# A decoder step on one core: the input projection streamed twice in 14 column pieces, tile 0 first, and the sample tile's page loads and due times moved

## The chip, the cores and the metric

The kernel runs on 1 core of one Trainium2 chip. The metric is the device time of one execution in microseconds (us). TensorE is called PE here, VectorE DVE, ScalarE ACT, GpSimd POOL and SyncE SP; PE's weight loads have a row of their own, PEld.

## The reference, cut to what matters

All of it is f32. 1024 prompt tokens are 8 tiles of 128 rows (tiles 0 to 7), and 8 sequences with 4 new tokens each are the sample tile (tile 8, 32 rows).

```python
h = rms_norm(x) @ w_in                       # 1024 -> 3400 columns
qa, ka, va, qi, ki, wi, qr, kr, vr, gr = split(h); rope on qa, ka, qi, ki, qr, kr
sc = sum_heads wi * relu(qi . ki)            # indexer over the causal keys
sel = top_k(sc, 256); att = softmax(qa . ka[sel]) @ va[sel]
ret = retention(qr, kr, vr, state) * silu(gr)   # the state runs on from tile to tile
h1 = x + concat(att, ret) @ w_out
n = rms_norm(h1); s = (n @ w_q) . sub_keys   # 8 heads, top 16 of 128 x 128 experts each
y = sum over 128 experts of gate * gelu(u[eid] . n) * v[eid]
out = rms_norm(h1 + y)
```

The sample tile does the same against a paged cache of 2048 tokens per sequence (indexer keys, keys and values, each in 8 gathers of pages) and needs no top 256 of its own tile but one over 2080 columns.

## The kernel before

The order of nearly all work is one list, `schedule`, that `make_schedule` (L347) writes before the program is built. Every engine walks through this list and issues its part of each entry, in order, so an engine that waits at an entry holds up all its later ones.

**Projection.** The list begins with nine entries `project`, tiles 1 to 8 and then tile 0 (`PROJECTED`). All of `w_in` (13.9 MB) lies in SBUF, loaded in 7 column blocks of 512 (the last 328). For each tile PE transposes x, multiplies 7 blocks of 8 accumulating matmuls (L854), ACT copies each block out of PSUM into one of two row buffers (L1632), DVE turns the rotary columns (`rotate`, L1246 to L1254), and SP stores the row buffer to `h_scratch` and the key outputs. Tile 0 comes last, and its row stays in `Hb`.

**A tile's front and back.** `front_steps` (L229) is the mixer of one tile: load its row from `h_scratch`, turn, score, decay and carry of the retention state, 32 rounds of `topk` (a MAX8 and a MATCH_REPLACE8 each, L1347 and L1348), the eight heads of attention, `mixT`. `back_steps` is the output projection `out` (8 chunks of `w_out`, streamed by SP through two buffers, L966), two `add`, `norm`, the queries and the choice of experts up to `pick`.

**Units.** A tile then has 64 units (the sample tile 16), each of two experts. POOL gathers an expert's row of u and v for 128 tokens, 1 MB, into a ring of 8 (L1834, `ring` at columns 16384 to 32768 of the buffer `weights`, where `w_in` lay before); DVE forms u . n (L1485), ACT gelu and a diagonal matrix, and PE adds diag times v to `yacc` (`sums`, L1029), which frees the ring's row. POOL asks for row n when row n - 8 is summed.

**The planner.** `make_schedule` keeps a model clock for PE and for DVE and, of the entries that could start next on the engine that is free first, takes the one that is due first. Each step has a cost, a count of steps back on which it depends, and a lag. A `Stream` spreads the due times of a front or back over a length:

```python
PERIOD, LEAD, ROW, LATENCY, NEAR = 400.0, 150.0, 2.62, 3.4, 0.4
fronts = [Stream(front_steps(t), (t - 2) * PERIOD - LEAD, PERIOD) for t in range(TILES + 1)]
backs = [Stream(back_steps(t), (t - 1) * PERIOD, 0.9 * PERIOD) for t in range(TILES + 1)]
```

A unit k of tile t is due at t * PERIOD + PERIOD * k / 64. Fronts run one after the other, and so do backs.

**Sample.** The front of tile 8 gathers its pages through POOL's queue, between the expert rows: `sscores` asks for indexer page b when page b - 2 has been transposed, `slogits` and `svalue` likewise for keys and values, two buffers each.

Of the kernel before, what the change touches and what calls it, by code (L numbers as in the profile page):

```python
# [20 lines left out]
ALU = mybir.AluOpType  # L21
# [3 lines left out]
P = 128  # L25
# [9 lines left out]
PROJECTED = list(range(1, TILES + 1)) + [0]  # L35
HA, HD, KVH = 8, 64, 2
HI = 8
# [78 lines left out]
def claims(what, t, part):  # L116
# [3 lines left out]
    if what == "project":  # L120
        if part == 0:
            names += [("xT", t, g) for g in range(2)]
        if part < TILES:
            names += [("xT", PROJECTED[part + 1], g) for g in range(2)]
        names += [("proj", t, n) for n in range(7)]
        if part:
            names.append(("keysT", PROJECTED[part - 1]))
        if part == TILES:
            names.append(("keysT", t))
# [99 lines left out]
def front_steps(t):  # L229
# [27 lines left out]
    else:  # L257
        steps = [Step("load", t, 0, "", 0, 1, 12.0), Step("sheads", t, 0, "P", 3.0, 1, 2.5), Step("spad", t, 0, "D", 4.0, 2, 0.3),
                 Step("sdecay", t, 0, "P", 1.2, 2), Step("sdecayed", t, 0, "D", 4.5, 1, 0.3), Step("sret", t, 0, "P", 10.0, 1, 0.5)]
        for k in range(NB + 1):  # L260
            if k < NB:
                steps += [Step("skd", t, k, "D", 0.6, 0, 0.3), Step("sstate", t, k, "P", 1.7, 1, 0.4)]
            if k:
# [4 lines left out]
                  Step("swiT", t, 0, "D", 1.6, 1, 0.3)]  # L268
        steps += [Step("sscores", t, b, "P", 6.5, 1, 8.0 if b < NB else 1.2) for b in range(NB + 1)]
# [6 lines left out]
        for g in range(2):  # L276
            if g:
                steps += [Step("slogits", t, (b, c), "P", 2.0, 1, 1.2 if c < 5 else 4.0) for b in range(4, 8) for c in range(6)]
# [12 lines left out]
def back_steps(t):  # L291
# [15 lines left out]
    return steps  # L307

# [35 lines left out]
PERIOD, LEAD, ROW, LATENCY, NEAR = 400.0, 150.0, 2.62, 3.4, 0.4  # L344


def make_schedule():  # L347
# [7 lines left out]
    s = [("project", t, p) for p, t in enumerate(PROJECTED)]  # L355
# [11 lines left out]
    def arrival(t, k):  # L367
        free = chosen[t] + LATENCY
# [6 lines left out]
    def heads():  # L375
        if front <= TILES:
            yield "front", fronts[front]
        if back <= TILES:
            yield "back", backs[back]

    def candidates():
        for kind, stream in heads():
# [10 lines left out]
            if what == "load" and t:  # L393
                ready = max(ready, mixed[t - 1])
# [6 lines left out]
        if t in chosen:  # L401
# [12 lines left out]
    while len(finished) <= TILES:  # L414
# [10 lines left out]
        if kind in ("front", "back"):  # L425
            stream = fronts[front] if kind == "front" else backs[back]
# [13 lines left out]
            if stream.head() is None and kind == "front":  # L440
# [32 lines left out]
def build(nc, x_p, x_s, cache_k, cache_v, cache_ik, state_in, pages, w_in, w_out, w_q, sk, uv,  # L473
# [3 lines left out]
    short, long = psum_plan(schedule), long_plan(schedule)  # L477
    score_no = {n[1:]: k for k, n in enumerate(n for n in short if n[0] == "score")}
# [10 lines left out]
    with ExitStack() as ctx:  # L489
# [28 lines left out]
        rs = sb("rs", [P, 8])  # L518
        tinya = sb("tinya", [P, 4])
# [5 lines left out]
        win = weights[:, 0:KC * INW].rearrange("p (k n) -> p k n", k=KC)  # L525
# [1411 lines left out]
```

## Time and profile before

| | |
|---|---|
| median of 3 runs | 3763.69 us (3759.24 to 3766.97) |
| the profiled execution | 3768.69 us, span of its instructions 3766.9 us |
| busy, share of the span | PE 84%, DVE 69%, ACT 33%, POOL 33% |
| DMA | 1242.28 MB, of them 1128.34 MB on POOL's queue |
| first expert row asked for | 604.64 us |

A row of the profile has the operation, its tiles (out<-in), its count, and either a start and a duration or a total and a mean in ns. "Idle before" is the time in which the engine waited before the group, with what ended it. An f32 matmul of the program is two MATMUL rows, so x112 is 56 matmuls. PEclk is the granted TensorE clock as a share of 2.4 GHz.

### The profile page before, as it was taken

How to read it: one execution, taken by the hardware profiler on the slowest of the kernel's cores; microseconds unless marked ns; L12 is line 12 of the kernel's file. 1: busy time of each engine (PE TensorE's matmuls, PEld its weight loads, DVE VectorE, ACT ScalarE, POOL GpSimd, SP SyncE). 2: the span in 40 equal slices, each digit the busy share in tenths (PEclk: the TensorE clock that was granted, in tenths of full speed). 3: DMA queues.
4: the chain of work that ended last, by engine and by line, in shares of the span. 5: the costliest groups of instructions: out<-in, count | busy, mean ns of one | idle time of the engine just before them, and what ended most of it. 6: DMA issues, size and time to landing. Idle time of an engine off the chain costs nothing.

```text
span 3766.9 us, 31960 instructions
## 1 busy us (share of the span) xinstructions
PE 3155.9 (84%) x9551; PEld 1545.3 (41%) x9551; DVE 2595.1 (69%) x6052; ACT 1251.1 (33%) x3568; POOL 1237.9 (33%) x1084
## 2 busy tenths in 40 slices
PE   9999766988798879878987899689887389896876
PEld 4444443543354335434543454245433244342421
DVE  1222248778868878888888888898846988443645
ACT  1111122453245326422642264226233033321322
POOL 0000002444344434433443344334342034442433
PEclk9999877999999999989999999899988689997999
DMA  5111126999999999999999999899998179997998
GB/s 202 54 49 47 63 75 261 417 421 422 369 409 421 410 367 409 413 377 387 417 419 355 375 391 420 327 378 405 366 393 330 54 304 421 421 387 269 421 421 342
DMA packets 190142, 1242.28 MB, mean 330 GB/s; under 512 B 22672, under 2 KB 27152, under 8 KB 50640
## 3 DMA queue, kind: packets, MB, share of 16 engines
q0 software_dynamic: 155520, 1128.34, 73.6%
q1 hardware_dynamic: 34448, 111.89, 7.9%
q8 instruction: 77, 1.26, 0.1%
q14 instruction: 97, 0.79, 0.1%
HBM read 1218.76 MB, written 20.72 MB: 329 GB/s over the span
## 4 chain that ended last, share of the span: by engine, by line
PE 46%; DMA 26%; DVE 21%; ACT 3%; issue 3%; POOL 1%; SPq 0%; ACTq 0%; DVEq 0%; POOLq 0%
PE yacc L1029 24%; DMA weights<-in_uv,eid 20%; PE bank L854 11%; DVE weights L1485 6%; DVE kv L1348 4%; DVE tiny L1347 3%; PE bank L992 3%; PE bank L966 2%; DMA weights<-in_w_out 2%; PE bank L918 1%; PE bank L942 1%; DVE weights L1214 1%; DMA kv<-in_cache_ik,gi 1%; DMA out_y_p<-nw 1%; POOL weights L1834 1%
## 5 line engine op out<-in xcount | busy, mean ns | idle before, releaser
L1029 PE MATMUL yacc<-weights,diag 128*128 128x512 f32 (+1 forms) x4224 | 1970.2, 616 | 233.2 <-ACT diag L1754 233.0
L1834 POOL DMA_INDIRECT weights<-in_uv,eid x1056 | 1210.3, 1146 | 2469.1 <-PE yacc L1029 1802.1
L1485 DVE CUSTOM_DVE_ANT_0 weights<-weights,xn 128x1024 f32<-128x1024 f32 x1056 | 1274.3, 1224 | 602.3 <-DMA weights<-in_uv,eid 589.1
L1029 PEld LDWEIGHTS yacc<-weights,diag 128*128 128x128 f32 (+1 forms) x4224 | 795.0, 194 | 1298.0 <-issue 910.1
L1744 ACT ACTIVATE gl<-hv 128x2 f32<-128x2 f32 x528 | 107.1, 203 | 1512.6 <-DVE hv L1485 1511.4
L1754 ACT ACTIVATE diag<-main,coef 128x128 f32<-128x128 f32 x1024 | 359.3, 394 | 161.6 <-PE yacc L1029 145.7
L1747 ACT ACTIVATE coef<-gl,gate 128x1 f32<-128x1 f32 x1056 | 253.3, 287 | 17.3
L966 PE MATMUL bank<-weights 128*128 128x512 f32 (+1 forms) x288 | 157.9, 685 | 108.4 <-DMA weights<-in_w_out 106.5
L1347 DVE MAX8 tiny<-kv 128x8 f32<-128x384 f32 (+6 forms) x224 | 245.0, 1094 | 3.1
L1348 DVE MATCH_REPLACE8 kv<-tiny,kv 128x384 f32<-128x384 f32 (+6 forms) x224 | 241.6, 1079 | 0.0
L854 PE MATMUL bank<-weights 128*128 128x512 f32 (+1 forms) x560 | 230.8, 574 | 3.0 <-DMA weights<-in_w_in 3.0
L854 PE MATMUL bank<-weights,mid 128*128 128x512 f32 (+3 forms) x448 | 183.1, 570 | 0.0
L854 PEld LDWEIGHTS bank<-weights 128*128 128x128 f32 x560 | 106.6, 191 | 125.3 <-issue 119.3
L992 PEld LDWEIGHTS bank<-weights 128*128 128x128 f32 x1152 | 142.2, 203 | 17.6 <-issue 12.0
L992 PE MATMUL bank<-weights 128*128 128x128 f32 (+1 forms) x1152 | 143.0, 286 | 3.5 <-ACT weights L1706 3.5
L1249 DVE TENSOR_TENSOR weights<-Hb,weights 128x80 f32<-128x80 f32 (+2 forms) x15 | 5.8, 389 | 192.4 <-ACT tinya L1634 192.1
L966 PEld LDWEIGHTS bank<-weights 128*128 128x128 f32 (+1 forms) x288 | 56.2, 204 | 195.5 <-issue 193.8
L854 PEld LDWEIGHTS bank<-weights,mid 128*128 128x128 f32 (+1 forms) x448 | 75.8, 170 | 105.6 <-issue 102.0
L1418 DVE FIND_INDEX8 weights<-weights 128x8 uint32<-128x128 f32 (+1 forms) x396 | 109.1, 288 | 0.0
L1249 DVE TENSOR_TENSOR weights<-spare,weights 128x80 f32<-128x80 f32 (+5 forms) x12 | 4.6, 386 | 142.2 <-ACT tinya L1634 141.9
L1414 DVE MAX8 weights<-weights 128x8 f32<-128x128 f32 (+1 forms) x396 | 96.1, 284 | 2.0 <-ACT weights L1730 0.8
L980 PE MATMUL bank<-main,xn 128*128 128x128 f32 (+1 forms) x72 | 13.0, 340 | 99.4 <-DVE xn L1401 99.4
(244 smaller groups left out, 2368.5 us busy)
## 6 DMA issues: line engine op xcount, KB each, us to landing
weights<-in_w_out SPq DMA_DIRECT2D x72, 512.0 KB, 7.7
weights<-in_uv,eid POOLq DMA_INDIRECT x1056, 11.5
weights<-in_w_in SPq DMA_DIRECT2D x6, 2048.0 KB, 19.5
Hb<-h_scratch SPq DMA_DIRECT2D x7, 1700.0 KB, 10.6
h_scratch<-Hb SPq DMA_DIRECT2D x4, 1700.0 KB, 5.5
h_scratch<-spare SPq DMA_DIRECT2D x3, 1700.0 KB, 5.5
nw<-in_wffn SPq DMA_DIRECT2D x9, 512.0 KB, 4.8
nw<-in_wfin SPq DMA_DIRECT2D x9, 512.0 KB, 14.0
```

Source lines behind the costliest of these rows:

```text
L854: mm = nc.tensor.matmul(b[0:R, 0:w], xT[p % 2][:, k, 0:R], win[:, k, 512 * n:512 * n + w], start=(k == 0), stop=(k == KC - 1))
L966: mm = nc.tensor.matmul(b[0:R, :], mixT[:, k, 0:R], wout_sb[i % 2][:, 512 * (k - k2):512 * (k - k2 + 1)], start=(k == 0), stop=(k == KC - 1))
L992: mm = nc.tensor.matmul(b[:, (h % 4) * R:(h % 4 + 1) * R], wq_sb[:, k, h * P:(h + 1) * P], nT[:, k, 0:R], start=(k == 0), stop=(k == KC - 1))
L1029: mm = nc.tensor.matmul(yacc[0:W, 512 * j:512 * (j + 1)], diag[:, n % 4, 0:W], ring[:, n % RING, D + 512 * j:D + 512 * (j + 1)], start=Fal ...
L1347: link(V.max(tiny[0:R, 40:48], a))
L1348: link(V.match_replace(a, tiny[0:R, 40:48], a, CHOSEN))
L1418: ins = V.max_index(idxs[:, half], vals[:, half], a)
L1485: ins = V.tensor_tensor_reduce(u, u, xn[:, t % 2, :], 1.0, 0.0, ALU.mult, ALU.add, hv[:, n % RING:n % RING + 1])
L1744: A.activation(gl[:, c:c + PAIR], hv[:, c:c + PAIR], ACT.Gelu).then_inc(gelu_ready, 1)
L1747: ins = A.activation(coef[:, c + s:c + s + 1], gl[:, c + s:c + s + 1], ACT.Copy, scale=gates[:, PAIR * k + s:PAIR * k + s + 1])
L1754: A.activation(diag[:, n % 4, 0:W], select[:, 0:W], ACT.Copy, scale=coef[:, n % RING:n % RING + 1]).then_inc(diag_ready, 1)
L1834: pool.indirect_dma_start(dst, None, table, bass.IndirectOffsetOnAxis(ap=ids, axis=0)).then_inc(s, 16)
```

## The change

`w_in` is stored on the host as 14 column pieces, one after the other, 13 of 256 columns (1 MB) and one of 72, and streamed twice through three buffers. The first time only tile 0 uses it: `piece` entries of tile 0, with the transposes of all other tiles' x (`rows`) between them. The second time each piece serves tiles 1 to 8 in turn. These 112 pieces are a third stream of the planner, `project_steps`, which is due last on PE and first on DVE; so tile 0's front and back are written into the list between them. A piece of tiles 1 to 8 goes through one of five small buffers (`hc`): ACT's copy waits for the buffer's last store, DVE turns pieces 0 to 9, SP stores 256 columns. No unit and no front of tile 1 can start before the last piece, since `ring` overlaps the pieces' buffers.

For the sample tile, POOL asks for the indexer pages into four buffers, the first two at `swi` and then three ahead, and for keys and values as soon as the buffer is free. The due times of its front are spread over 1.5 PERIOD, and three lags are changed.

```diff
-PROJECTED = list(range(1, TILES + 1)) + [0]
+COLS = [(c, 256) for c in range(0, 1280, 256)] + [(1280, 72)] + [(c, 256) for c in range(1352, 3400, 256)]
...
-                  Step("swiT", t, 0, "D", 1.6, 1, 0.3)]
-        steps += [Step("sscores", t, b, "P", 6.5, 1, 8.0 if b < NB else 1.2) for b in range(NB + 1)]
+                  Step("swiT", t, 0, "D", 1.6, 1, 12.0)]
+        steps += [Step("sscores", t, b, "P", 6.5, 1, 2.0 if b < NB else 1.2) for b in range(NB + 1)]
...
+def project_steps():
+
+    steps, late = [], None
+    for n in range(PIECES):
+        for t in range(1, TILES + 1):
+            steps.append(Step("piece", t, n, "P", 3.5 if n != 5 else 1.7, 0, 0.7))
+            if late:
+                steps.append(Step("rotate", late[0], late[1], "D", 2.2 if 6 <= late[1] < ROTATED else 1.4 if late[1] < 6 else 0.0, 2, 0.3))
+                if late[1] in (2, 5):
+                    steps.append(Step("keep", late[0], late[1], "P", 0.4, 1, 0.6))
+            late = (t, n)
+    return steps + [Step("rotate", late[0], late[1], "D", 0.0, 1, 5.0)]
...
-    s = [("project", t, p) for p, t in enumerate(PROJECTED)]
+    s = [("rows", 0, 0)]
+    for n in range(PIECES):
+        s.append(("piece", 0, n))
+        if n in (2, 5):
+            s.append(("keep", 0, n))
+        if 1 <= n <= TILES:
+            s.append(("rows", n, 0))
...
-    fronts = [Stream(front_steps(t), (t - 2) * PERIOD - LEAD, PERIOD) for t in range(TILES + 1)]
+    fronts = [Stream(front_steps(t), (t - 2) * PERIOD - LEAD, PERIOD if t < TILES else LAST * PERIOD) for t in range(TILES + 1)]
...
+    project, projected = Stream(project_steps(), 1e5, PERIOD), []
+    project.due = [1e5 if e.on == "P" else -1e6 for e in project.steps]
...
-        free = chosen[t] + LATENCY
+        free = max(chosen[t], projected[0]) + LATENCY
...
             if what == "load" and t:
-                ready = max(ready, mixed[t - 1])
+                if not projected:
+                    continue
+                ready = max(ready, mixed[t - 1], projected[0])
...
+            def piece(t, n):
+                R = rows(t)
+                c0, w = COLS[n]
+                act.wait_ge(x_scaled, t + 1)
...
+                    if k >= HCS:
+                        act.wait_ge(hc_out[k % HCS], 16 * stored_by[k - HCS])
...
-                        pool.wait_ge(rotated, TILES + 1)
-                        pool.wait_ge(h_ready, TILES + 1)
+                        pool.wait_ge(rotated, len(turned_at))
+                        copied(pool, ("proj", TILES, PIECES - 1))
+                        for i in range(HCS):
+                            pool.wait_ge(hc_out[i], 16 * stores[i])
+                        pool.wait_ge(keys_kept, len(kept_no))
```

**PE at the end of the projection.** Before, where the last two `project` entries (tile 8, tile 0; L854) meet the first matmuls of tile 0's front (turn L868, decay L876, hold L886):

```order
L854 MATMUL bank<-weights,mid 32x512 x48
L854 MATMUL bank<-weights,mid 32x328 x8
L836 MATMUL bank<-main,Hb 128x128
L837 MATMUL bank<-main,xn 128x128
L854 MATMUL bank<-weights 128x512 x48
L854 MATMUL bank<-weights 128x328 x8
...
L868 MATMUL bank<-main,Hb 128x128 x16
L876 MATMUL bank<-spare 128x128 x4
```

Now, from tile 0's last pieces on (pieces L900, turn L921, decay L929, hold L939, attention L995):

```order
L900 MATMUL bank<-weights,mid 128x256 x40
L900 MATMUL bank<-weights 128x256 x24
L921 MATMUL bank<-main,Hb 128x128 x16
L929 MATMUL bank<-spare 128x128 x4
L900 MATMUL bank<-weights 128x256 x8
L939 MATMUL bank<-Hb,spare 128x128
...
L900 MATMUL bank<-weights 128x256 x24
L900 MATMUL bank<-weights 32x256 x8
L995 MATMUL bank<-kv,spare 128x128
```

Tile 0's front and back now stand between pieces of the other tiles; its last step, `pick` 7, stands behind 56 of the 112 pieces, and 56 follow without any step of a tile between them but the seed of `yacc`.

**DVE in tile 0's units.** Before, from the start of the units: the rounds of tile 2's top 256 (L1347, L1348) stand between the row products (L1485):

```order
L1347 MAX tiny<-kv 128x8
L1348 MATCH_REPLACE kv<-tiny,kv 128x384
L1485 ISA weights,hv<-weights,xn 128x1024
L1485 ISA hv 128x1
L1485 ISA weights,hv<-weights,xn 128x1024
L1485 ISA hv 128x1
L1347 MAX tiny<-kv 128x8
L1348 MATCH_REPLACE kv<-tiny,kv 128x384
```

Now, from the end of unit 16 (row products L1560; tile 2's scores L1410 and L1412; tile 1's `add` L1468 and `norm` to L1476; tile 2's carry and retention L1394, L1378; rounds L1422, L1423):

```order
L1560 ISA weights,hv<-weights,xn 128x1024
L1560 ISA hv 128x1
L1410 TENSOR_SCALAR kv<-mid,Hb 128x384
L1412 SCALAR_TENSOR_TENSOR kv<-mid,Hb,kv 128x384
L1468 TENSOR_TENSOR h<-bank,h 128x512
L1412 SCALAR_TENSOR_TENSOR kv<-mid,Hb,kv 128x384 x6
...
L1476 SCALAR_TENSOR_TENSOR xn<-h,tiny,nw 128x1024
L1394 SCALAR_TENSOR_TENSOR state<-state,bank 128x128 x4
...
L1378 TENSOR_TENSOR Hb<-Hb 128x512
L1422 MAX tiny<-kv 128x8
L1423 MATCH_REPLACE kv<-tiny,kv 128x384
```

Between unit 16 and unit 17 there are now 8 scores, both `add` and the `norm` of tile 1, decay, carry and retention of tile 2, and 26 rounds on 384 columns; before, no two units of this tile had more than three rounds between them.

**DVE in tile 6's units.** Before, from the end of unit 12, the sample tile's rounds on 2080 columns:

```order
L1485 ISA weights,hv<-weights,xn 128x1024
L1485 ISA hv 128x1
L1558 COPY kv<-bank 32x32
L1564 COPY kv<-spare 32x4x128 x4
L1214 TENSOR_TENSOR kv<-kv,dec 32x32
L1347 MAX tiny<-kv 32x8
L1348 MATCH_REPLACE kv<-tiny,kv 32x2080
```

Now, from the end of unit 5:

```order
L1639 COPY kv<-spare 32x4x128 x4
L1267 TENSOR_TENSOR kv<-kv,dec 32x32
L1422 MAX tiny<-kv 32x8
L1423 MATCH_REPLACE kv<-tiny,kv 32x2080
L1468 TENSOR_TENSOR h<-bank,h 128x512
L1560 ISA weights,hv<-weights,xn 128x1024
L1560 ISA hv 128x1
L1560 ISA weights,hv<-weights,xn 128x1024
L1560 ISA hv 128x1
L1422 MAX tiny<-kv 32x8
L1423 MATCH_REPLACE kv<-tiny,kv 32x2080
```

Before, 21 rounds stood between units 12 and 13 and then one between any two units; now the 32 rounds stand singly, or in twos, between units 5 and 46. The second half of the sample's `slogits` has moved from tile 6's units 36 to 63 to tile 6's unit 61 to tile 7's unit 20, and its choice of experts ends behind unit 47 of tile 7 instead of 38.

## Rows read from the trace of the kernel before

**Rows 1.** The page's slices, 40 of 94 us: DMA share in tenths, and GB/s.
```profile
DMA  5111126999999999999999999899998179997998
GB/s 202 54 49 47 63 75 261 417 421 422 369 409 421 410 367 409 413 377 387 417 419 355 375 391 420 327 378 405 366 393 330 54 304 421 421 387 269 421 421 342
```
**Rows 2.** Windows: start:end length, busy us (count) by engine, PEclk, DMA share, GB/s.
```profile
613.80:952.80 339.00, 292.40 (x840) 139.50 (x841) 278.28 (x682) 136.27 (x393) 149.13 (x127) 0.96 1.01 420
...
2397.60:2784.50 386.90, 340.38 (x1163) 177.77 (x1161) 311.03 (x716) 146.75 (x405) 148.10 (x133) 0.93 0.94 375
2784.50:3288.40 503.90, 373.40 (x1171) 175.03 (x1171) 370.81 (x627) 150.19 (x431) 162.92 (x145) 0.87 0.77 311
3288.40:3671.60 383.20, 305.41 (x872) 138.12 (x873) 185.83 (x382) 101.71 (x346) 145.27 (x133) 0.92 0.93 375
3671.60:3766.90 95.30, 66.34 (x140) 15.36 (x140) 49.34 (x102) 21.56 (x85) 28.70 (x26) 0.93 0.83 343
```
**Rows 3.** Windows of the start: projection, then tile 0's chain.
```profile
60.00:377.00 317.00, 317.00 (x825) 143.74 (x824) 72.42 (x273) 49.75 (x129) 0.00 (x0) 1.00 0.15 53
433.00:604.00 171.00, 100.27 (x476) 76.29 (x477) 99.28 (x401) 46.57 (x110) 0.00 (x0) 0.72 0.23 84
```
**Rows 4.** Timelines: PE's first and last projected tile, POOL's first row.
```profile
12.64 47.55 PE L854 MATMUL bank<-weights 128*128 128x512 f32 x112 [2.99 <-DMA weights<-in_w_in]
...
387.17 45.78 PE L854 MATMUL bank<-weights 128*128 128x512 f32 x112
...
604.64 1.08 POOL L1834 DMA_INDIRECT weights<-in_uv,eid  x1 [604.19 <-DVE gate L1475]
```
**Rows 5.** Timeline of DVE: `rotate`, then a norm of x.
```profile
61.02 0.24 DVE L1249 TENSOR_TENSOR weights<-Hb,weights 128x80 f32<-128x80 f32 x1 [45.94 <-ACT tinya L1634]
62.18 0.23 DVE L1249 TENSOR_TENSOR weights<-Hb,weights 128x72 f32<-128x72 f32 x1
67.64 1.42 DVE L1232 BATCH_NORM_STATS2 tiny<-weights 128x6 f32<-128x512 f32 x2
72.08 0.16 DVE L1226 TENSOR_TENSOR tiny<-tiny,tinyb 128x1 f32<-128x1 f32 x1
```
**Rows 6.** Groups of PE by line, 433 to 604.6 us.
```profile
L966 PE MATMUL bank<-weights 128*128 128x512 f32 x38 | 21.8, 717 | 9.1 <-DMA weights<-in_w_out 7.9 <-ACT weights L1713 1.2
L1008 PE MATMUL bank<-keysT,weights 128*128 128x256 f32 x16 | 3.6, 379 | 0.0
```
**Rows 7.** The page's DMA issues: line, count, KB each, us to landing.
```profile
weights<-in_w_out SPq DMA_DIRECT2D x72, 512.0 KB, 7.7
h_scratch<-spare SPq DMA_DIRECT2D x1, 425.0 KB, 3.4
```
**Rows 8.** Groups of DVE by shape in tile 0's units, 613.8 to 952.8 us.
```profile
L1347 DVE MAX8 tiny<-kv 128x8 f32<-128x384 f32 x30 | 16.8, 559 | 0.6
L1348 DVE MATCH_REPLACE8 kv<-tiny,kv 128x384 f32<-128x384 f32 x30 | 16.3, 542 | 0.0
L1466 DVE TENSOR_REDUCE weights<-weights 128x128 f32<-128x2048 f32 x2 | 4.6, 2283 | 0.0
```
**Rows 9.** Groups of DVE by shape in tile 6's units, 2784.5 to 3288.4 us.
```profile
L1347 DVE MAX8 tiny<-kv 32x8 f32<-32x2080 f32 x32 | 74.1, 2314 | 0.8
L1348 DVE MATCH_REPLACE8 kv<-tiny,kv 32x2080 f32<-32x2080 f32 x32 | 73.5, 2296 | 0.0
```
**Rows 10.** Timeline of DVE: the two row products around the block of rounds.
```profile
2871.03 1.23 DVE L1485 CUSTOM_DVE_ANT_0 weights<-weights,xn 128x1024 f32<-128x1024 f32 x1 [1.71 <-DMA weights<-in_uv,eid]
...
2986.87 1.23 DVE L1485 CUSTOM_DVE_ANT_0 weights<-weights,xn 128x1024 f32<-128x1024 f32 x1
```
**Rows 11.** Windows: around that block, and where the sample's attention comes back.
```profile
2866.00:3060.00 194.00, 99.78 (x368) 52.77 (x367) 181.54 (x166) 40.62 (x106) 31.35 (x29) 0.74 0.44 165
...
3380.00:3460.00 80.00, 47.70 (x100) 16.41 (x99) 24.82 (x54) 13.37 (x50) 16.86 (x16) 0.79 0.67 254
```
**Rows 12.** Group of PE's weight loads by shape, 60 to 377 us.
```profile
L854 PEld LDWEIGHTS bank<-weights 128*128 128x128 f32 x336 | 63.6, 190 | 72.5 <-issue 68.9
```

More of the change, by code:

```diff
@@ L119, in claims @@
     nch = (t + 4) // 4
[L120 to L129, printed above, removed]
+    if what == "rows":
+        names += [("xT", t, g) for g in range(2)]
+    elif what == "piece":
+        names.append(("proj", t, part))
+    elif what == "keep":
+        names.append(("keysT", t, part))
     elif what == "turn":
@@ L367, in arrival @@
     def arrival(t, k):
-        free = chosen[t] + LATENCY
+        n0 = SLOTS * t + PAIR * k
+        if any(n >= 0 and n not in summed for n in range(n0 - 4, n0 - 4 + PAIR)):
+            return None
+        free = max(chosen[t], projected[0]) + LATENCY
         for n in range(SLOTS * t + PAIR * k - RING, SLOTS * t + PAIR * (k + 1) - RING):
@@ L400, in candidates @@
         t, k = dot
-        if t in chosen:
+        if t in chosen and projected:
             at = arrival(t, k)
@@ L439, in make_schedule @@
                 mixed[t] = end
-            if stream.head() is None and kind == "front":
+            if stream.head() is None and kind == "project":
+                projected.append(end)
+            elif stream.head() is None and kind == "front":
                 front += 1
@@ L477, in build @@
     short, long = psum_plan(schedule), long_plan(schedule)
+    kept_no = {e[1:]: k for k, e in enumerate(e for e in schedule if e[0] == "keep")}
+    pieces = [e[1:] for e in schedule if e[0] == "piece" and e[1]]
+    piece_no = {e: k for k, e in enumerate(pieces)}
+    turned_at = {e: k for k, e in enumerate(e for e in pieces if e[1] < ROTATED)}
+    stores = [0] * HCS
+    stored_by = []
+    for k, (t, n) in enumerate(pieces):
+        stores[k % HCS] += 1 + 2 * (n == 2) + (n == 5)
+        stored_by.append(stores[k % HCS])
     score_no = {n[1:]: k for k, n in enumerate(n for n in short if n[0] == "score")}
@@ L678, in build @@
         g_used = sem("g_used")
+        ik_in = [sem(f"ik_in{i}") for i in range(4)]
         smax_ready = sem("smax_ready")
@@ L1190, in svalue @@
                     fill(mm, ("satt", g))
-            steps = {"project": project, "turn": turn, "decay": decay, "hold": hold, "carry": carry, "score": score, "attend": attend,
+            steps = {"rows": turn_rows, "piece": piece, "keep": keep_keys, "turn": turn, "decay": decay, "hold": hold, "carry": carry, "score": score, "attend": attend,
                      "mixT": turn_mix, "out": out, "nT": turn_norm, "peerq": peer_queries, "keys": match_keys,
```

405 lines of the change are left out of this document (226 added, 179 removed).

## The prediction

> **What bounds the kernel now.** I read the slices of the span first, then cut the span at the first row product of each tile, and only then looked inside the stretches that fell out. In the slices [rows 1] the reader sees three phases: six slices (565 us) in which the DMA engines move 47 to 75 GB/s but for the first, a long middle at about 400 to 422 GB/s, and a hole of one to two slices (54 and 304 GB/s) near 2950 us. The middle is bound by transfers: tile 0's stretch takes 339 us at 420 GB/s with a DMA share of 1.01 [rows 2], so one expert row of 1.05 MB costs 2.5 us and a unit of two rows 5.0. Against that rate tile 5's stretch (375 GB/s) has 41 us of idle DMA, tile 6's (311 GB/s over 503.9 us) 131, and tile 7's (375) 41. So what can be won is the time ahead of the first row and the idle in the last tiles.
>
> The first row is asked for at 604.64 us [rows 4]. Until 433 us PE projects nine tiles, busy all the time at a granted clock of 1.00 (2.4 GHz) with the DMA share at 0.15; then comes tile 0's chain, 171 us in which PE is busy for 100 at a mean clock of 0.72 [rows 3]. The two do not overlap, and nothing needs them to be apart but the order.
>
> **The start.** PE's work does not shrink: a tile of 3400 columns takes 45.8 us [rows 4], a piece of 256 columns 3.45. First pass, tile 0 alone: PE starts at 12.6 us [rows 4]. From piece 1 to 9 DVE has, beside a `rotate` (1.2 us from one group to the next), the norm of another tile's x, 67.64 to 72.24 us, 4.6 us [rows 5]. PE needs less per round (3.45 and a transpose), and it waits for DVE at both `keep` entries, as do the x loads that SP issues in order, with piece loads queued behind them. So eight rounds of 5.8 us, then five pieces of 3.45: 12.6 + 46 + 17 = 76 us. Were DVE hidden, PE's own row gives 60 (12.64 + 47.55).
>
> Second pass: 8 x 45.8 = 366 us of pieces. To that comes tile 0's chain on PE: 100 us x 0.72 = 72 at the full clock, but that stretch also holds tile 1's front; I take 48, bounds 35 and 72. Stalls of PE between: the waits for `w_out` were 7.9 us there [rows 6], I take 10; eight pieces of only 72 columns (1 us of PE) meet a `rotate` and a step of the choice of experts on DVE (2.3 us, rows 8), and the `keep` behind each holds PE for some 2 us, 16 in all; 9 for the rest. With 5 us for 18 more transposes and 5 for the last store's landing (3.4 us for 425 KB, rows 7) and POOL's waits, the first row is asked for at 76 + 366 + 48 + 35 + 5 + 5 = 535 us, 70 earlier. Bounds: 60 + 366 + 35 + 10 + 9 = 480 (125 earlier), 76 + 366 + 72 + 60 + 9 = 583 (22 earlier). The second copy of `w_in` (13.9 MB) is free: a piece is used for 27 us, and the DMA share there was 0.15 [rows 3].
>
> **What is late next.** Before, tile 1's whole front ran beside tile 0's chain, ahead of the first row. Now it can start only when the last piece is done, so it falls into tile 0's units, and the planner, which finds tile 2's front overdue there, puts a block between units 16 and 17 on DVE: 26 rounds of (0.56 + 0.54 + 0.1) us [rows 8], 31 us; `norm` with its product, 6; scores, decay, retention and carry, some 47 operations at 0.3 us (16 took 4.6 in rows 5), 14. Ahead of the second `add` PE needs six chunks of `w_out`, two at a time, 7.7 us each [rows 7]: 23 us. That is 74 us without a row product. POOL gets no new row until units 15 and 16 are summed and then only eight: rows cover 20 us, `w_out` and x (3.5 MB) 9. Idle DMA: 45 us, and about 9 until the pipe is full again (604.64 to the first product at 613.8). I take 55; not below 25, since DVE's own 51 exceed what eight rows cover; not above 83, with no cover at all. In tile 0's units before there was no idle DMA to absorb this [rows 2]. So tile 1's first row product comes 70 - 55 = 15 us earlier, bounds 100 earlier to 61 later. From there the order on DVE is the same as before up to tile 5, within a few rounds, and I cost tiles 1 to 5 at nothing (+-10).
>
> **The sample tile.** Before, 114.7 us pass between two row products, 2872.2 to 2986.9 [rows 10], and the 194 us around it move 165 GB/s, 118 us of idle [rows 11]: 21 rounds of 2.31 + 2.30 us [rows 9] with tile 7's `norm` behind them. Now rounds and units alternate from unit 5 to 46. A round and a unit cost DVE 4.7 + 2.5 = 7.2 us against 5.0 on the DMA engines, so this part is bound by DVE, not by transfers: of DVE's 371 us in tile 6 [rows 2] some 296 lie there, at 97% busy 305 us; the other 22 units take 110 and value pages 10. Tile 6's stretch becomes 425 instead of 504, -79. Bounds: its bytes at 420 GB/s need 373 (-131); at 82% busy DVE needs 455 (-49).
>
> The page loads asked for ahead I cost at nothing in tiles 5 and 6 (-15 to +5): their waits hardly show, the DMA share of tile 5 being 0.94 [rows 2]. POOL waits for `swi` and for each transposed page with expert rows queued behind it, as before. Tile 7 inherits four key pages (4 MB, 10 us). The wait for the sample's attention through DRAM, 80 us at 254 GB/s, 32 us idle [rows 11], stays, since as many units stand between `sout` and `add` as before. Tile 7: +10, bounds -10 to +30. The sample tile's own 95 us stay [rows 2]. Sum of this part: -69, bounds -156 to -14.
>
> **Sum.** -15 - 69 = -84 on the profiled execution's 3768.7 us: 3685. That run is 5 us above the median of the three shown, so I predict 3680. The likeliest case's own range is 3610 to 3740.
>
> **Rivals.**
> *More is kept* (0.18): the block in tile 0's units costs its lower bound, since `w_out` lands faster while the DMA engines idle (h_scratch landed in 3.4 us on a quiet queue, rows 7), and tile 6 goes near its byte bound: -70 + 25 - 100 = -145, about 3620. Against it: the DVE rounds are on record and cannot shrink.
> *The stall is only moved* (0.08): tile 0 starts earlier, but tile 1's front takes it all back (+10), and tile 6 and 7 sit at their upper bounds (-19): about 3755.
> *Slower, the ring of five buffers* (0.06): ACT must not fill a buffer before its last store has landed. A buffer's round is copy 0.5, `rotate` 1.2 and the landing; at 3.4 us [rows 7] that is 5 against 17 for five pieces. It decides from a landing of 16 us on. If stores land as the slowest seen, 20 us, a round is 22, a piece 4.4 instead of 3.45, and 112 pieces cost 106 us more: about 3785.
> *Small matmuls* (0.04): cutting blocks of 512 into pieces of 256 doubles the weight loads, some 1000 more of 190 ns [rows 12]. What the trace shows is 256 columns in 3.6 / 8 = 0.45 us, half of the 45.8 / 56 = 0.82 of a matmul of 512 [rows 4, 6], so the loads hide. Shown in full they would cost 190 us, 3870. The Trainium skill speaks for this rival: Perfetto Trace Analysis, section Matmuls, says "Larger matmuls are more efficient than smaller matmuls, when possible", and TensorE: Matmul & The Clock Gate, section Back-to-back issue gap, that the spacing of a stream is set by the load and the matmul together. By that rule the second pass alone would be longer by those loads; the row at 256 columns differs, and I go by the row.
>
> **The numbers.** Forecast 0.64. A change of under 0.2% (about 7.5 us) cannot be told from none. Faster: 0.62 of the forecast, 0.18, 0.05 of the moved stall: 0.85. Same: 0.02 and 0.03 of those, and a little of the ring: 0.06. Slower: 0.09. The range 3600 to 3755 leaves out both slower rivals and the edges of the forecast.
>
> **What would show it.** Right: POOL's first row at 510 to 560 us, PE at clock 1.0 from 80 us on with its longest pauses at `w_out` and the `keep` of piece 5; a gap of 60 to 85 us between two row products of tile 0, at unit 17, behind which tile 1 begins at 900 to 990; no gap over 20 us in tile 6 and DVE at over 95% there. Wrong: a first row after 583 (the second pass costs more than its matmuls), ACT waiting for the stores of `hc`, no gap in tile 0's units, or tile 6 at 420 GB/s throughout, when DVE was not what bounded it.

## The result, and the profile after

The changed kernel takes 3728.18 us (median, 3723.23 to 3735.75) against 3764.24 for the kernel before: a ratio of 0.9907, 95% interval 0.9888 to 0.9927, that is 36 us faster. The forecast was 84 faster, in the range 3600 to 3755. The sign and the range held; the size is under half. The profiled execution took 3735.75 us, its span is 3734.0, so it lies 7.6 above the median, and the one of before 4.5 above its own.

The slices of the changed kernel answer to [rows 1]:

```profile
DMA  7322239499999999998999999899998978999698
GB/s 278 121 64 70 69 142 379 183 421 422 373 414 416 415 364 404 420 407 358 415 415 360 366 397 418 340 373 394 380 378 350 376 296 306 411 399 364 232 422 347
```

The quiet start is shorter, but a slice with 183 GB/s now stands behind the first one at 379, the hole near 2950 us has become two slices of about 300, and there is a new one of 232 near 3500. The windows by tile (start:end, length, busy us by engine PE, PEld, DVE, ACT, POOL, then PEclk, DMA share, GB/s) answer to [rows 2, 11]: tile 0, in it the longest pause between two row products, tiles 1 to 5 together, tile 6 in three parts (units 0 to 5, 6 to 45, 46 to 63), tile 7 and the sample tile.

```profile
541.70:950.40 408.70, 329.18 (x1030) 167.65 (x1029) 315.46 (x806) 181.44 (x463) 149.62 (x127) 0.93 0.88 357
639.40:711.20 71.80, 48.50 (x240) 33.69 (x240) 52.05 (x144) 16.44 (x30) 3.75 (x4) 0.83 0.43 157
950.40:2784.60 1834.20, 1587.40 (x4927) 804.45 (x4926) 1511.10 (x3489) 727.70 (x2037) 745.66 (x642) 0.94 0.97 391
2784.60:2850.30 65.70, 57.45 (x203) 24.95 (x201) 27.39 (x54) 20.54 (x53) 23.35 (x22) 0.97 0.87 326
2850.30:3128.40 278.10, 218.16 (x595) 98.75 (x596) 273.07 (x454) 78.31 (x244) 92.26 (x83) 0.91 0.86 333
3128.40:3233.30 104.90, 91.27 (x312) 45.25 (x311) 65.64 (x121) 35.60 (x105) 44.80 (x37) 0.92 0.93 366
3233.30:3639.50 406.20, 337.04 (x963) 154.31 (x962) 185.89 (x382) 118.48 (x378) 144.11 (x136) 0.91 0.89 360
3639.50:3734.00 94.50, 64.67 (x140) 15.12 (x140) 49.41 (x102) 21.58 (x85) 26.04 (x26) 0.95 0.84 347
```

The same three parts of tile 6 in the kernel before:

```profile
2784.50:2828.10 43.60, 33.59 (x97) 15.36 (x98) 19.89 (x43) 13.84 (x41) 16.80 (x14) 0.89 0.96 387
2828.10:3193.90 365.80, 258.95 (x871) 127.62 (x870) 305.27 (x507) 99.86 (x280) 105.18 (x93) 0.84 0.69 273
3193.90:3288.40 94.50, 80.86 (x205) 32.05 (x203) 45.65 (x78) 36.49 (x112) 40.94 (x38) 0.98 1.01 421
```

So the two profiles differ like this. Tile 0's first row product comes 72 us earlier (613.8 to 541.7); its stretch is 70 longer (339 to 409), so tile 1 begins 2 earlier. Tiles 1 to 5 take the same (1831.7 and 1834.2), and tile 6 begins at the same time. Tile 6 is 55 shorter (503.9 to 448.7): its middle wins 88, its first six units lose 22, its last eighteen 10. Tile 7 loses 23 (383.2 to 406.2). That is the 33 us between the two spans.

The start itself. In the timeline of POOL (start, duration, operation, idle before), the first row, which answers to [rows 4]:

```profile
532.86 1.07 POOL L1907 DMA_INDIRECT weights<-in_uv,eid  x1 [532.41 <-issue]
```

In the page's groups, the pieces of tiles 1 to 8 on PE (busy us, mean ns, idle before):

```profile
L900 PE MATMUL bank<-weights 128*128 128x256 f32 (+3 forms) x1792 | 389.0, 378 | 0.0
```

In the list of waits from 60 to 530 us, ACT's longest:

```profile
ACT weights L1709 <- PE bank L900: 329.9, 112, 5.7
```

The first row is asked for at 532.86 us; the forecast said 535. The 112 pieces of the second pass keep PE busy for 389.0 us, and PE never waits ahead of them. They are 104 pieces of 256 columns and eight of 72. In the groups by shape from 82.3 us to their end at 529.2 (128*32 is the sample tile):

```profile
L900 PE MATMUL bank<-weights 128*128 128x256 f32 x1456 | 321.0, 380 | 0.0
L900 PE MATMUL bank<-weights 128*32 128x256 f32 x208 | 47.3, 381 | 0.0
L900 PE MATMUL bank<-weights 128*128 128x72 f32 x112 | 19.8, 355 | 0.0
...
L900 PE MATMUL bank<-weights 128*32 128x72 f32 x16 | 2.1, 328 | 0.0
```

A piece of 256 columns takes 3.5 us, one of 72 columns 2.7. The first of the 72-column pieces takes 1.91 us, a later one 3.53 (timeline of PE); from 284.1 to 304.6 us the granted clock is 0.50:

```profile
281.11 1.91 PE L900 MATMUL bank<-weights 128*128 128x72 f32 x16
284.67 0.47 PE L913 MATMUL bank<-main,weights 128*128 128x128 f32 x1 [1.65 <-DVE weights L1326]
284.94 3.53 PE L900 MATMUL bank<-weights 128*128 128x72 f32 x16
...
284.10:304.60 20.50, 19.49 (x91) 18.16 (x92) 19.36 (x100) 4.55 (x18) 0.00 (x0) 0.50 0.14 27
```

ACT's copies of all 112 pieces wait for PE's results and never for a store of `hc`.

Two of DVE's waits from 3440 to 3545 us, in tile 7 (waiting operation, what it waits for: total, times, longest):

```profile
DVE h L1468 <- PE bank L1019: 40.0, 2, 25.7
...
DVE weights L1489 <- ACT weights L1803: 15.0, 1, 15.0
```

These are the three pauses between row products there (26.4, 20.8 and 19.9 us, at units 38, 40 and 44). Before, there were two (27.2 and 13.8, at units 20 and 22). The third is new.

### The profile page after: what moved, and what is told of

The parts are those of the page before. It is cut to its first block, busy times and chain, and to the rows that moved or that the text cites. A ratio compares the mean times of both kernels' runs of the same rounds, so it can differ in the third digit from the quotient of the medians.

```text
span 3734.0 us, 34891 instructions
## 1 busy us (share of the span) xinstructions
PE 3186.9 (85%) x10559; PEld 1723.1 (46%) x10559; DVE 2628.5 (70%) x6430; ACT 1287.1 (34%) x3646; POOL 1232.8 (33%) x1084
## 4 chain that ended last, share of the span: by engine, by line
PE 47%; DMA 23%; DVE 23%; ACT 3%; issue 3%; POOL 1%; SPq 0%; ACTq 0%; POOLq 0%; DVEq 0%
PE yacc L1082 24%; DMA weights<-in_uv,eid 19%; PE bank L900 11%; DVE weights L1560 8%; DVE kv L1423 3%; DVE tiny L1422 3%; PE bank L1019 3%; PE bank L1045 3%; DMA weights<-in_w_out 3%; PE bank L995 1%; PE bank L971 1%; DMA out_y_p<-nw 1%; POOL weights L1907 1%; DVE weights L1267 1%; DVE tiny L1285 1%
## 5 line engine op out<-in xcount | busy, mean ns | idle before, releaser
L1082 PE MATMUL yacc<-weights,diag 128*128 128x512 f32 (+1 forms) x4224 | 1998.2, 622 | 301.7 <-ACT diag L1827 301.4
L1560 DVE CUSTOM_DVE_ANT_0 weights<-weights,xn 128x1024 f32<-128x1024 f32 x1056 | 1271.1, 1224 | 697.4 <-DMA weights<-in_uv,eid 684.8
L900 PE MATMUL bank<-weights 128*128 128x256 f32 (+3 forms) x1792 | 389.0, 378 | 0.0
L900 PEld LDWEIGHTS bank<-weights 128*128 128x128 f32 (+1 forms) x1792 | 318.6, 186 | 64.5 <-issue 8.5
L1019 PE MATMUL bank<-weights 128*128 128x512 f32 (+1 forms) x288 | 155.5, 678 | 114.1 <-DMA weights<-in_w_out 109.8
L1422 DVE MAX8 tiny<-kv 128x8 f32<-128x384 f32 (+6 forms) x224 | 245.0, 1094 | 2.8
L1423 DVE MATCH_REPLACE8 kv<-tiny,kv 128x384 f32<-128x384 f32 (+6 forms) x224 | 241.6, 1079 | 0.0
L1709 ACT ACTIVATE weights<-bank,rx 128x256 f32<-128x256 f32 (+1 forms) x112 | 51.7, 462 | 329.9 <-PE bank L900 329.9
L1045 PEld LDWEIGHTS bank<-weights 128*128 128x128 f32 x1152 | 145.8, 208 | 16.8 <-issue 11.2
L1019 PEld LDWEIGHTS bank<-weights 128*128 128x128 f32 (+1 forms) x288 | 56.3, 203 | 199.8 <-issue 199.4
L1304 DVE TENSOR_TENSOR diag<-weights 128x32 f32<-128x32 f32 (+3 forms) x80 | 18.1, 226 | 143.1 <-ACT weights L1709 142.5
L971 PEld LDWEIGHTS bank<-kv,mid 128*128 128x128 f32 x576 | 74.3, 192 | 27.6 <-issue 26.7
L1560 DVE DVE_READ_ACCUMULATOR2_ANT hv<- 128x1 f32 x1056 | 86.0, 81 | 0.0
```

The source lines that it names most:

```text
L900: mm = nc.tensor.matmul(b[0:R, 0:w], xT[t][:, k, 0:R], wch[j % 3][:, k * w:(k + 1) * w], start=(k == 0), stop=(k == KC - 1))
L971: mm = nc.tensor.matmul(o[:, g * HD:(g + 1) * HD], mid[:, m % 2, k * P:(k + 1) * P], vall[:, kt, HD * (g % 2):HD * (g % 2) + HD], start=(k ...
L1019: mm = nc.tensor.matmul(b[0:R, :], mixT[:, k, 0:R], wout_sb[i % 2][:, 512 * (k - k2):512 * (k - k2 + 1)], start=(k == 0), stop=(k == KC - 1))
L1045: mm = nc.tensor.matmul(b[:, (h % 4) * R:(h % 4 + 1) * R], wq_sb[:, k, h * P:(h + 1) * P], nT[:, k, 0:R], start=(k == 0), stop=(k == KC - 1))
L1082: mm = nc.tensor.matmul(yacc[0:W, 512 * j:512 * (j + 1)], diag[:, n % 4, 0:W], ring[:, n % RING, D + 512 * j:D + 512 * (j + 1)], start=Fal ...
L1422: link(V.max(tiny[0:R, 40:48], a))
```

## The experiments

**The start alone.** The changed kernel with the sample tile as before: one PERIOD of due times, lags 0.3, 8.0 and 4.0 again, and the old page loads.

```diff
-PERIOD, LEAD, LAST, ROW, LATENCY, NEAR = 400.0, 150.0, 1.5, 2.62, 3.4, 0.4
+PERIOD, LEAD, LAST, ROW, LATENCY, NEAR = 400.0, 150.0, 1.0, 2.62, 3.4, 0.4
-                  Step("swiT", t, 0, "D", 1.6, 1, 12.0)]
+                  Step("swiT", t, 0, "D", 1.6, 1, 0.3)]
...
```

> The change without anything of the sample tile: the projection in pieces stays, the sample tile's page loads, lags and due times are those of before. Theory A (the start gives its 72 us back in one pause of tile 0): first row asked for at 533 us, a pause of some 72 us at unit 17 of tile 0, tile 1's first row product at 950, tile 6 as long as before (504), total within 6 us of 3764. Theory B (the start is worth the 15 us of the forecast, and the sample part is what fell short): tile 1 at 935 to 940, total 3745 to 3752.

Measured: 3748.31 us, ratio 0.9955 (0.9940 to 0.9971), 16 below before. Its windows of tile 0, tile 6 and tile 7:

```profile
539.20:946.70 407.50, 327.93 (x1030) 167.12 (x1029) 315.36 (x805) 181.38 (x463) 150.12 (x127) 0.92 0.88 358
...
2771.40:3271.10 499.70, 374.82 (x1175) 172.19 (x1175) 370.81 (x627) 149.67 (x432) 164.13 (x144) 0.88 0.78 314
3271.10:3650.70 379.60, 307.73 (x879) 138.05 (x878) 186.16 (x382) 102.77 (x347) 145.56 (x134) 0.93 0.94 380
```

The total is theory B's. The pause is theory A's: 71.7 us at unit 17, and tile 1 at 946.7, only 6 earlier than before. The other 10 us lie in the later tiles: this execution took 1824.7 from tile 1 to tile 6, while six others with the same list, or nearly the same, up to there took 1831.8 to 1837.5. So a single profile places these 10 us no better than the reading of tile 1 does, and the medians decide: the start is worth 16 us, the sample part the remaining 20. Tiles 6 and 7 together took 879.3 here and 854.9 in the changed kernel, 24 less, which agrees. The change has one more line in the planner, and it stands in this run too: a unit is listed only when the row sums of the unit two before it are. Without that line the planner's list has the block ahead of units 19 and 20 instead of 17; no run leaves it out, so its part in the 16 us is open.

**The start and the pages.** As above, with the page loads of the change kept.

> The change with its page loads, but the sample tile's due times and lags of before. If the pages asked for ahead are worth nothing by themselves (as the forecast had it): within 6 us of the start alone, the pause of about 115 us in tile 6 still there. If they carry part of the sample tile's gain: 10 to 30 us below it, with the pause in tile 6 shorter. If the due times carry all of it, this one and the start alone agree and the changed kernel lies some 35 us below both.

Measured: 3753.83 us, ratio 0.9972 (0.9963 to 0.9981); tile 6 takes 504.9, with pauses of 21.3 and 90.3 us at units 14 and 15. The pages asked for ahead win nothing by themselves, as forecast. The due times and lags, with these page loads in place, carry the sample part's gain: 26 us between this kernel and the change.

**Without the block.** The fronts of tiles 1 to 5 get due times at which they can run.

```diff
-    fronts = [Stream(front_steps(t), (t - 2) * PERIOD - LEAD, PERIOD if t < TILES else LAST * PERIOD) for t in range(TILES + 1)]
+    fronts = [Stream(front_steps(t), *{1: (0.0, 120.0), 2: (60.0, 340.0), 3: (360.0, 340.0), 4: (700.0, 360.0), 5: (1050.0, 400.0)}.get(t, ((t - 2) * PERIOD - LEAD, PERIOD if t < TILES else LAST * PERIOD))) for t in range(TILES + 1)]
```

> The changed kernel with the due times of the fronts of tiles 1 to 5 moved to where these fronts can now run (0 to 120, 60 to 400, 360 to 700, 700 to 1060, 1050 to 1450 in the planner's clock), so that the 26 rounds of tile 2 stand between tile 0's units one or two at a time. Theory A: no pause over 20 us in tile 0, its stretch 345 to 365 us instead of 409, tile 1's first row product at 887 to 907, total 3670 to 3688. Rival C (the stretch is long because tile 1's front and 3.7 MB more fall into it, not because of the block): the stretch stays above 390 or the pause comes back in tile 1, total above 3712.

Measured: 3711.37 us, 17 below the change. Tile 0's stretch is 392.0 instead of 408.7, and two pauses of 31.7 and 15.7 us stand in it, at units 21 and 22. That lies between the two expectations, nearer to C: the rounds' standing together cost 17, not 50. The timeline of DVE in the first of the two pauses shows what stood behind them:

```profile
663.38 0.69 DVE L1468 TENSOR_TENSOR h<-bank,h 128x512 f32<-128x512 f32 x1 [11.81 <-PE bank L1019]
...
676.47 0.69 DVE L1468 TENSOR_TENSOR h<-bank,h 128x512 f32<-128x512 f32 x1 [12.39 <-PE bank L1019]
```

DVE stands at tile 1's two `add` for 24 us with row products queued behind, because PE's `out` waits for `w_out`, two chunks at a time. In the changed kernel the long pause, with DVE busy for 52.1 of its 71.8 us, held such a wait too, but a shorter one (waits from 639.4 to 711.2 us):

```profile
PE bank L1019 <- DMA weights<-in_w_out: 9.4, 1, 9.4
```

**The way back of the sample tile**, from its attention `sout` through DRAM to `out`, `add` and the choice of experts. `sout` lag 30 instead of 14, 8 behind every second chunk of `w_out` of the sample tile and behind its `keys`.

> The changed kernel with longer planner lags on the sample tile's way back (sout to mixT 30 instead of 14, 8 between two pairs of w_out chunks and ahead of keys), so that units stand ahead of the entries at which DVE waited 26, 14 and 15 us in tile 7. Theory (DVE's order makes these waits cost): the three pauses go, tile 7's stretch 365 to 385 instead of 406, total 3700 to 3712. Rival (the chain through DRAM is itself what ends last): the choice of the sample tile's experts ends later, the gain reappears as a wait ahead of tile 8's first row, total within 8 us of 3728.

Measured: 3710.58 us, 18 below the change; tile 7 takes 387.0. The three pauses are gone, as the theory had it, but one of 32.9 us has come, at unit 53. There DVE waits 22.9 us at `top`, for scores that stand on PE behind the four query products in a row (27.7 us).

**The query products apart.** Before the change, row sums stood between the four `peerq` of the sample tile; now they follow one another. Here they depend on one another again, with a lag.

```diff
-    steps += [Step("peerq", t, i, "P", 3.8, 1 if i == 0 else 0) for i in range(4)]
+    steps += [Step("peerq", t, i, "P", 3.8 if t < TILES else 7.0, 1 if i == 0 or t == TILES else 0, 1.2 if t < TILES else 5.0) for i in range(4)]
```

> The changed kernel with the sample tile's four query products (32 matmuls of 32 columns each) apart, with row sums between them, as they stood before the change. If the long run of narrow matmuls is what lowered the granted clock to 0.50: each group takes 3.65 us again (14.6 in all instead of 22.9), the third pause of tile 7 (20 us) shrinks to under 8, total 3712 to 3722. If the clock fell because of the pauses ahead of it, the groups stay at 0.2 us per matmul, total within 6 us of 3728.

Measured: 3713.46 us, 15 below the change, tile 7 at 388.9, and the pause at unit 44 is gone. The timeline of PE in the changed kernel:

```profile
3504.68 9.09 PE L1045 MATMUL bank<-weights 128*128 128x32 f32 x64
3514.22 13.84 PE L1045 MATMUL bank<-weights 128*128 128x32 f32 x64 [0.46 <-ACT weights L1779]
```

The window of their second half:

```profile
3514.20:3528.00 13.80, 13.78 (x65) 13.80 (x65) 3.70 (x6) 0.00 (x0) 0.00 (x0) 0.50 0.29 121
```

And the timeline of PE with the products apart:

```profile
3501.32 3.65 PE L1045 MATMUL bank<-weights 128*128 128x32 f32 x32
3504.80 8.81 PE L1082 MATMUL yacc<-weights,diag 128*128 128x512 f32 x16
3513.45 3.65 PE L1045 MATMUL bank<-weights 128*128 128x32 f32 x32
```

The same 128 MATMUL rows take 22.9 us in a row and 14.6 apart, and the two pauses ahead of them (28.5 and 18.9 us, at units 38 and 40) are still there: so these pauses alone are not what made them slow. In a row, PE is busy but for 0.46 us, and its granted clock is 0.50 (1.2 GHz) for the second half. Apart, it falls too, but for 3.4 us only, in the row sums behind the first group (8.81 us instead of 7.11):

```profile
3505.40:3508.80 3.40, 3.40 (x6) 1.32 (x5) 1.23 (x2) 0.19 (x1) 0.53 (x1) 0.50 0.99 366
```

**The sample tile's rounds at half width.**

```diff
+                if t == SAMPLE:
+                    a = scs[:, SL - 1040:SL]
                 link(V.max(tiny[0:R, 40:48], a))
```

> The changed kernel with the sample tile's 32 rounds on the last 1040 of the 2080 columns, so that part of its top 256 is left out and DVE has about 74 us less work between units 5 and 46 of tile 6. If DVE bounds this stretch (97 to 99% busy in its middle): units 6 to 46 take 205 to 220 us instead of 278, the total falls by 55 to 75, to 3653 to 3673. If transfers or PE bound it: the stretch falls by less than 25, total above 3700.

Measured: 3690.28 us, 38 below the change. The middle of tile 6 (units 6 to 45):

```profile
2847.20:3086.50 239.30, 203.53 (x593) 94.00 (x594) 207.44 (x453) 78.36 (x244) 95.50 (x83) 0.95 0.95 383
```

The middle falls by 39 us, not by 58 to 73. DVE was what bound it, at 273 of 278 us; with 66 us of DVE work less the DMA engines do, at a share of 0.95. So DVE costs some 40 us there against what the transfers need (the 39 of this run, and the same from the DMA share of 0.86 over 278 us in the changed kernel); my expectation had left the key pages out of the bytes.

**The indexer steps further apart.** The lag between two `sscores` is 4 instead of 2.

> The changed kernel with the lag between two sscores 4 instead of 2, so that the steps on the indexer pages stand further apart. If PE bounds the first six units of tile 6 (42.6 of 45.4 us busy, six sscores in six units): these units take 45 to 52 us instead of 66; the rounds then begin three units later with some 23 us of DVE work in one piece, total between 3712 and 3728. If POOL's waits for the pages bound them, the 66 us stay, total 3725 to 3740.

Measured: 3735.31 us, 7 above the change. The first six units of tile 6, and the forty behind them:

```profile
2779.60:2822.60 43.00, 37.23 (x126) 16.12 (x127) 19.85 (x44) 16.24 (x45) 12.28 (x13) 0.92 0.96 387
2822.60:3129.80 307.20, 234.16 (x664) 105.87 (x663) 281.06 (x464) 81.89 (x252) 100.91 (x90) 0.91 0.82 320
```

POOL's waits for PE's transposes of the pages, in the changed kernel's first six units and in these:

```profile
POOL kv L1907 <- PE bank L1153: 18.9, 3, 8.0
...
POOL kv L1907 <- PE bank L1153: 16.9, 2, 13.0
```

The first six units take 43.0 us again, as before the change, with nearly the same wait of POOL, which speaks for PE's order and not POOL as what made them 65.7. It does not show the `sscores` alone to be the cause: these units hold five of them instead of six, and by the list `splace`, the first round, the first `add` and a chunk of `out` have moved behind them as well. What they win the next forty lose (278 to 307): the rounds begin later, and the same DVE work meets fewer units.

**One number for `w_out`.** A lag of 6 behind every second chunk, for all tiles.

```diff
-        steps.append(Step("out", t, j, "P", 1.8, 1 if j in (0, 4) else 0, 0.4))
+        steps.append(Step("out", t, j, "P", 1.8, 1 if j % 2 == 0 else 0, 6.0 if j % 2 else 0.4))
```

> The changed kernel with one number alone: 6 behind every second w_out chunk, for all tiles, so that PE does other work while the next pair lands. PE waited 79 us for w_out in tiles 1 to 5 of the changed kernel. Theory: these waits are what the run with all moves won beyond tile 0 and tile 7: the stretch from tile 1's to tile 6's first row product falls from 1834 to 1800 to 1815, tile 7 by 10 to 20, total 3688 to 3705. Rival (there the wait is cover, and the gain came from the later fronts): the stretch stays within 6 of 1834, total above 3712.

Measured: 3678.77 us, 49 below the change, better than expected. PE's wait for `w_out` from tile 1's to tile 6's first product, in the list of waits of the kernel before (total, times, longest):

```profile
PE bank L966 <- DMA weights<-in_w_out: 79.1, 8, 13.8
```

In the changed kernel:

```profile
PE bank L1019 <- DMA weights<-in_w_out: 79.3, 8, 14.1
```

With the lag:

```profile
PE bank L1019 <- DMA weights<-in_w_out: 32.6, 7, 10.2
```

This stretch falls from 1834.2 to 1801.6 us, tile 7 from 406.2 to 392.6, and the first row product, behind tile 0's own `out`, comes 9 us earlier:

```profile
936.30:2737.90 1801.60, 1584.06 (x4936) 801.52 (x4934) 1516.42 (x3498) 727.81 (x2040) 751.55 (x643) 0.96 0.98 398
...
3185.20:3577.80 392.60, 333.55 (x965) 157.21 (x964) 186.14 (x381) 118.73 (x378) 140.87 (x136) 0.92 0.92 372
```

The same number set in the kernel before:

> The kernel before the change with that same one number: 6 behind every second w_out chunk. Its PE waited 79 us for w_out in tiles 1 to 5, as the changed kernel's did. If the gain belongs to these waits and not to the change: the stretch from tile 1's to tile 6's first row product falls from 1832 to 1797 to 1812, total 25 to 45 below 3764. If it came about only with the pieces: within 6 of 3764.

Measured: 3731.29 us, ratio 0.9907 (0.9890 to 0.9923). Its stretch is 1808.7 instead of 1831.7 us, and its tile 7 takes 360.7 instead of 383.2, though its first row product comes 8.5 us later (622.3):

```profile
962.10:2770.80 1808.70, 1591.16 (x4953) 806.82 (x4951) 1516.34 (x3498) 729.06 (x2041) 747.72 (x643) 0.95 0.98 395
3273.70:3634.40 360.70, 299.09 (x872) 136.51 (x873) 185.97 (x382) 101.67 (x346) 141.92 (x133) 0.95 0.98 398
```

One number in the old kernel is worth as much as the whole change, and it has nothing to do with it.

**All of it.** The later fronts, the lag behind `w_out`, a lag of 24 behind `sout` and of 5 behind the sample tile's `keys`, and its query products apart.

> The changed kernel with three moves of the planner's numbers: the fronts of tiles 1 to 5 due where they can run (as in the run without the block), 6 between pairs of w_out chunks of every tile and 24 behind sout (so that units stand ahead of add), and the sample tile's four query products apart from each other. If the losses in tile 0 and tile 7 are separate and both come from the order of the list, their gains add: tile 0's stretch 365 to 385 instead of 409, tile 7's 365 to 385 instead of 406, total 3672 to 3692 against 3728. If the chains themselves are the limit, what goes from one pause comes back at the next: above 3700.

Measured: 3649.38 us, ratio to before 0.9705 (0.9692 to 0.9719), 79 below the change and 23 under the expected range, which had not counted the `w_out` waits of tiles 1 to 5. Tile 0 takes 379.8 us, tiles 1 to 5 1810.1, tile 6 450.3, tile 7 376.7. The losses do add up.

**The query products of every tile apart** (lag 1.5 for the prompt tiles).

> The run with all moves, and the four query products of every tile apart from each other. The pause of 23.7 us left at unit 28 of tile 0 stands behind 15 us of query products on PE. If they cause it: it falls under 10, total 3630 to 3645 against 3649. If not: within 6 of 3649.

Measured: 3641.76 us, ratio to before 0.9673 (0.9660 to 0.9686). Tile 0's last pause is gone and its stretch is 369.4; 8 us won where 4 to 19 were expected. This is the fastest version by the median.

**The sample tile's due times over 1.6 PERIOD**, beside the last one.

> The run before this one with the sample tile's due times spread over 1.6 PERIOD instead of 1.5. The rounds lie further apart in tile 6, and its choice of experts ends behind unit 59 of tile 7 instead of 57. If DVE's share in tile 6 is what still costs: tile 6 shorter by 10 to 25, total 5 to 20 below the run before this one. If what is taken out of tile 6 comes back in tile 7 or at tile 8's first row: within 5 of it or slower.

Measured: 3644.42 us (3635.12 to 3645.09), the same within the spread. Windows of tiles 6 and 7 of this kernel:

```profile
2708.60:3147.40 438.80, 357.96 (x1051) 162.75 (x1050) 365.23 (x625) 131.72 (x397) 153.31 (x141) 0.93 0.89 343
3147.40:3537.20 389.80, 333.97 (x1007) 154.81 (x1008) 186.88 (x385) 120.50 (x381) 142.00 (x136) 0.92 0.94 379
```

And of the one with 1.5:

```profile
2717.40:3168.90 451.50, 368.40 (x1109) 169.68 (x1108) 366.14 (x627) 134.21 (x402) 163.35 (x142) 0.92 0.87 338
3168.90:3547.10 378.20, 326.02 (x966) 148.62 (x965) 186.24 (x381) 119.24 (x378) 147.64 (x136) 0.94 0.96 388
```

Tile 6 gives 13 and tile 7 takes 12: with the later steps as they are, this exchange is even.

## Why the prediction was right or wrong

**The first row: right.** 532.9 us against 535. In part this was luck: the parts were off and made up for each other. The last piece of the first pass ends on PE at 82 us instead of 76, and from there to the last piece's end at 529.2 it took 447 instead of the 366 + 48 + 35 + 5 = 454. In these 447 us the pieces took 389 instead of 366, the rest of PE's work 47 instead of 53, and PE waited 10 instead of 35. "Eight pieces of only 72 columns (1 us of PE)" took 2.7 each, while PE's waits for DVE there, which I had put at 16, came to 2.0.

**The block in tile 0's units: right in place and length, 15 short in price.** The pause is 71.8 us at unit 17 (74 forecast). At 157 GB/s instead of 420 it leaves 45 us idle (45 forecast; 41 by the DMA share of 0.43). But "I take 55" held 9 for the rest; the stretch is 70 longer. By bytes it moved 3.5 MB more than before (357 GB/s over 408.7 us against 420 over 339), 8 us, and by the same rate 16 us of idle lie outside the pause. The added bytes were not in my sum. Inside the pause DVE's 51 us were right (52.1), but the 23 us for six chunks of `w_out` were not what filled the rest: PE waited 9.4 us for `w_out`, and DVE waited for other results of PE behind it. The rounds' standing together is only the smaller part of the price: with the rounds spread out 17 us came back, with the lag behind `w_out` and the query products apart as well 39 in all (408.7 to 369.4).

**The start's sum of -15: met by the medians** (-16, interval -23 to -11), not by its terms: 72 - 70 is 2, and the profiles show only 2 to 6 of it at tile 1's first product. Where the rest lies is open, so that the sum came out is not to the credit of its working.

**The sample part's -69: wrong; this is the step that failed.** It is -20 by the medians, -32 by the two profiles, in two terms. "Tile 6's stretch becomes 425 instead of 504" came out at 448.7. Its DVE part was right in kind: units 5 to 45 took 292 us (2836 to 3128) where 305 were forecast, and the half-width run shows DVE as the bound. The failed term is "the other 22 units take 110 and value pages 10": they took 156. I had priced them by transfers. In the first of them PE's order sets the pace: the lag of `sscores`, 8 to 2, puts six of these steps into six units, beside the seed, the first chunks of `out` and the row sums (PE busy for 57.5 of 65.7 us). The run with a lag of 4 bears this out, without taking the steps apart, and shows that a wider spacing gains nothing in all: the rounds need that early start. In the last eighteen units (104.9 us, 94.5 before) half of the sample tile's `svalue` steps now stand, and POOL waits 15.6 us for them to free the buffers of pages, with expert rows queued behind it; no run takes that apart. "Tile 7: +10" came out at +23. I wrote that the wait through DRAM stays, "since as many units stand between `sout` and `add` as before". It did stay (two pauses, 47 us instead of 41), but I did not follow the steps behind it: the four query products, once between row sums, had moved together, and that made a third pause of 20 us, which goes when they are set apart. The list itself tells where they stand: all four behind unit 41 of tile 7, and before the change behind units 24, 26, 28 and 30.

**The rivals.** The ring of five buffers: refuted, ACT never waited for a store. The 20 us that I took for the slowest store is a load's (`in_state_in`, 20.5); the slowest store of the kernel before landed in 14.9, short of the 16 at which this rival begins. Small matmuls showing their weight loads: refuted for the pieces of 256 columns, 3.5 us each against the 3.45 taken from 256-column rows, but not for the eight of 72 columns: by its columns such a piece would take 1.0 us, and it took 1.91 ahead of the fall of the clock, 3.53 behind it, with PE's weight loads busy for 18.2 of 20.5 us. The sentence of the Trainium skill on larger matmuls (Perfetto Trace Analysis, section Matmuls) did bear on this case, but on these and on the sample tile's 32-column products, where I had not applied it. The stall only moved: in part what happened; the start's 72 us were nearly all given back in tile 0. More is kept: did not happen.

## What to carry to other kernels

An edit that takes a barrier away moves work into the stage behind it: price that work there by DVE, by PE, by its bytes and by what its engine waits for in order, and not by the one resource that bounds the stage on average. Before spreading or speeding up anything, read the list of waits of an engine that is not the bottleneck: PE's 79 us for `w_out` stood in the first profile, and in a kernel whose engines all follow one list each such wait holds back the row sums, and so the next rows; letting other work stand there was worth as much as the change. When a planner's numbers change, compare what now stands together that stood apart.

## What the runs showed of the hardware

TensorE's clock fell to half while the engine was busy. In the changed kernel PE has worked from 3487 us, the end of a wait of 6.3 us, with hardly a pause (16.7 of 17.0 us) when the sample tile's 128 MATMUL rows of 32 columns begin; over the first 64 the granted clock is 0.78 in the mean, over the second 64, with PE and its weight loads busy for the whole 13.8 us, 0.50 (1.2 GHz). With row sums of 512 columns between groups of 32, each group takes 3.65 us in the run with the products apart.

The other kernels say the same, with an exception. In all six in which the 128 rows follow one another (the changed one, without the block, the longer way back, half width, the indexer steps, the one number for `w_out`) they take 23.3 to 28.2 us, at a mean clock of 0.50 to 0.61. In the eight in which they stand in four groups, a group takes 3.65 to 4.16 us, but in three of them (all of it, and the two runs built on it) the first group takes 7.0, at 0.50. At the start, the pieces of 72 columns ran at 0.50 from 284.1 to 304.6 us; PE had waited 1.65 us before, and then was busy for 19.5 of 20.5.

In the run with the longer way back, PE had waited 1.4 and 3.5 us shortly before, and the clock is 0.50 over all 128 products; its window of them:

```profile
3522.30:3550.40 28.10, 27.64 (x129) 27.54 (x130) 5.33 (x10) 1.66 (x6) 0.00 (x0) 0.50 0.33 116
```

The Trainium skill (TensorE: Matmul & The Clock Gate, section HAM oscillation — how this bites in real kernels) tells of a clock that falls where PE waits for data between its products. The fall in the way-back run agrees with that, though there the clock stays at 0.50 while PE is busy for 27.6 of 28.1 us; the changed kernel shows the fall without such a wait just ahead of it, and there the measurement decides. That the products' standing together keeps the clock low for some 20 us and more is shown by setting them apart; why it does, and why the first group is slow in three runs, is not.
